# ScalarE's store wait and the first activation loads at the start of the output phase

### Which function is being tuned?

```python
def peer(h, w_query, sub_keys, u_tab, v_tab):
    ...
    eidx = jnp.take_along_axis(cidx, pos, axis=-1)
    gate = jax.nn.softmax(best, axis=-1)
    def one(args):
        xb, ib, gb = args
        act = jax.nn.gelu(jnp.einsum('td,thkd->thk', xb, u_tab[ib]), approximate=False) * gb.astype(xb.dtype)
        return jnp.einsum('thk,thkd->td', act, v_tab[ib])
    ...
```

### Which lines change?

ScalarE's wait for all activation stores, ahead of the output phase's loop, is taken out. SyncE issues the loads of the activation tiles 2 and 3 ahead of its wait for the gate stores, each as soon as `a_ready` says that its buffer is free; in the loop the loads then begin with tile 4. The second gate tile keeps its place: in the loop, behind the waits for the gate stores and the activation stores.

```diff
@@ peer_tail_stage, block.sync
             def step(b, r):
-                if r + 2 < BATCHES:
+                if 4 <= r + 2 < BATCHES:
                     sp.wait_ge(a_ready, b + 1)
                     load_hidden(b + 2, r + 2)
@@
                 hidden_sync(k, sp, body * g0 + i, body * g0 + i)
                 store_gates(i)
+            for b in range(2, 4):
+                sp.wait_ge(a_ready, b - 1)
+                load_hidden(b, b)
             sp.wait_ge(stored[1], 16 * QUARTERS * rounds + 1)
             for i in range(2):
                 sp.wait_ge(k.hid_stored[i], 16 + 16 * (BATCHES // 2))
@@ peer_tail_stage, block.scalar
             hidden_scalar(k, act, BATCHES - 1, BATCHES - 1, lambda: high(0, 0))
-            for i in range(2):
-                act.wait_ge(k.hid_stored[i], 16 + 16 * (BATCHES // 2))
             each_step(act, step, 4 * SLOTS)
```

### Where does the old version spend its time?

How to read it: one execution, slowest core, us unless ns; L and a number is a source line. 1 busy time by engine, 2 the same in 40 slices (tenths; PEclk the granted TensorE clock), 3 DMA queues, 4 the chain that set the end, 5 groups by cost and what they waited for, 6 DMA issues and landing times. The chain is left out here.

```text
span 2925.8 us, 36529 instructions
## 1 busy us (share of the span) xinstructions
PE 2673.3 (91%) x13817; PEld 2176.6 (74%) x13821; DVE 1840.2 (63%) x3174; ACT 1065.9 (36%) x1682; POOL 1033.3 (35%) x494
## 2 busy tenths in 40 slices
PE   6897886989979999999997999999899979999999
PEld 3675774333357877778875899999899968888887
DVE  6958644111140627708855069998889967888888
ACT  2224642222332332126733333334455533333333
POOL 1223112222213334221132337887323233444442
PEclk8896897999969999998998999999999989999999
DMA  7730034999823434410042226787598799999995
GB/s 297 305 137 4 1 134 168 393 399 366 337 95 112 171 117 175 164 56 1 13 161 88 82 95 213 284 282 268 174 306 276 299 368 361 366 390 386 383 386 221
DMA packets 135610, 646.25 MB, mean 221 GB/s; under 512 B 21680, under 2 KB 22576, under 8 KB 91184
## 3 DMA queue, kind: packets, MB, share of 16 engines
q1 hardware_dynamic: 86512, 483.81, 44.1%
q0 software_dynamic: 48384, 158.38, 14.6%
q10 hardware_dynamic: 576, 2.27, 0.2%
HBM read 620.26 MB, written 75.50 MB: 238 GB/s over the span
## 5 line engine op out<-in xcount | busy, mean ns | idle before, releaser
L186 PE MATMUL psum<-h_hi,w_hi 128*128 128x384 f32 (+1 forms) x1808 | 672.9, 372 | 28.7 <-DVE h_lo L563 8.3
L187 PE MATMUL psum<-h_lo,w_hi 128*128 128x384 f32 (+1 forms) x1808 | 660.2, 365 | 0.0
L188 PE MATMUL psum<-h_hi,w_lo 128*128 128x384 f32 (+1 forms) x1808 | 659.0, 365 | 0.0
L167 POOL TENSOR_TENSOR w_lo<-ring,w_hi 128x2048 fp32r<-128x2048 f32 x64 | 302.8, 4731 | 744.7 <-ACT w_hi L160 704.6
L186 PEld LDWEIGHTS psum<-h_hi,w_hi 128*128 128x128 f32 x1808 | 347.6, 192 | 66.8 <-issue 24.3
L188 PEld LDWEIGHTS psum<-h_hi,w_lo 128*128 128x128 f32 x1808 | 346.5, 192 | 34.7
L187 PEld LDWEIGHTS psum<-h_lo,w_hi 128*128 128x128 f32 x1808 | 347.3, 192 | 33.4 <-issue 1.7
L2449 ACT ACTIVATE w_hi<-ring 128x2048 fp32r<-128x2048 f32 x127 | 242.5, 1910 | 219.8 <-PE psum L188 200.9
L186 PE MATMUL psum<-w_hi,a_hi 128*128 128x512 f32 x768 | 301.8, 393 | 19.5 <-DVE a_lo L2934 13.4
L187 PE MATMUL psum<-w_lo,a_hi 128*128 128x512 f32 x768 | 300.5, 391 | 0.0
L188 PE MATMUL psum<-w_hi,a_lo 128*128 128x512 f32 x768 | 300.4, 391 | 0.0
(11 more groups left out here) (483 smaller groups left out, 4633.9 us busy)
## 6 DMA issues: line engine op xcount, KB each, us to landing
ring<-in_weights SPq DMA_DIRECT2D x199, 1024.0 KB, 6.3
w_expert_in<-in_experts_in SPq DMA_DIRECT2D x32, 2048.0 KB
hid_dram<-hid_acts SPq DMA_DIRECT2D x64, 384.0 KB
gates_dram<-block_gates SPq DMA_DIRECT2D x24, 1024.0 KB
hid_tiles<-hid_dram SPq DMA_DIRECT2D x64, 384.0 KB
gate_tiles<-gates_dram SPq DMA_DIRECT2D x15, 1536.0 KB, 12.1
o<-in_ada_later SPq DMA_DIRECT2D x16, 1024.0 KB, 5.8
w_expert_down<-in_experts_down SPq DMA_DIRECT2D x16, 1024.0 KB
```

The source lines that it names most:

```text
L167: k.nc.gpsimd.tensor_tensor(lo, slot(k, n), hi.bitcast(F32), ALU.subtract).then_inc(k.w_ready, 1)
L186: k.nc.tensor.matmul(out, hi, x_hi, start=start, stop=False)
L187: k.nc.tensor.matmul(out, hi, x_lo, start=False, stop=False)
L188: return k.nc.tensor.matmul(out, lo, x_hi, start=False, stop=stop)
```

### How fast was the old version?

| | before |
|---|---|
| median of 3 executions | 2927.9 us |
| profiled execution, its own time | 2927.54 us |
| its span in the profile | 2925.8 us |
| PE busy | 2673.3 us (91%) |
| DVE busy | 1840.2 us (63%) |
| ACT busy | 1065.9 us (36%) |
| POOL busy | 1033.3 us (35%) |
| DMA, mean rate | 221 GB/s |

### What was expected?

TensorE was taken to bound the output phase. The terms 1.1 + 6.0 + 3 - 2, about 8 us off 2927.9 us, gave 2920 us, 8 times in 10 between 2914 and 2926.

### What happened to the run time?

New time over old: 0.9969, so close to no change.

| | before | after |
|---|---|---|
| median, same comparison (15 executions each) | 2924.26 us | 2912.72 us |
| ratio, 95% interval | 1 | 0.9969 (0.9955 to 0.9982) |
| profiled execution, its own time | 2927.54 us | 2917.75 us |
| its span | 2925.8 us | 2915.9 us |
| PE busy | 2673.3 us (91%) | 2674.7 us (92%) |

On the 2927.9 us known when the prediction was made, the ratio is 2918.8 us (2914.7 to 2922.6). Busy times have hardly moved: what has changed is waiting.

A forecast was written before the change was run, and what follows sets the result against it.

The forecast's parts named there:

- The two long idle stretches of TensorE, 13.4 us in front of batch 1 and 6.0 us in front of batch 3, are where the change acts: Output phase: TensorE's only two long gaps come from ScalarE's 17.4 us store wait and from tile 3 behind the gate tile.
- Batch 1 starts 10 us earlier, and most of that is only moved in front of batch 2: Without ScalarE's wait, batch 1 starts near 2378.2 instead of 2388.2; TensorE then idles some 8 us before batch 2.
- Tile 2 lands a little earlier, so batch 2 starts 1.1 us earlier: Tile 2, still queued behind stores and a weight tile, lands near 2390 against 2391.1; batch 2 starts near 2396.7, not 2397.85.
- The idle time in front of batch 2 costs 2 us of low clock: After idling some 8 us before batch 2, TensorE restarts at the low clock, an estimated loss of 2 us.
- Tile 3 ahead of the gate tile takes away the 6.0 us wait in front of batch 3, and the 3 us of low clock behind it: Tile 3 lands beside tile 2; batch 3 follows batch 2 near 2407 instead of 2412.3, saving 6.0 us and some 3 us.
- The strongest way to the other side, later tiles coming late on a full DMA: Second gate tile or later weights come late, TensorE gets gaps of 10 us or more in batches 4 to 8: 2930 us.

### Why was the prediction right in its sum and where its terms were off?

The prediction was 2920 us, 8 us off the time before, by these steps. The measured median of 2912.7 us lies just below the range of 2914 to 2926 us that was forecast; beside it the kernel before took 2924.3 us, 3.6 us less than the 2927.9 us that the forecast started from, and on that base the ratio gives 2918.8 us for the changed kernel. Whether the gain is over or under 0.3% is not settled: 0.31% and, repeated, 0.26%.

*The two long idle stretches of TensorE, 13.4 us in front of batch 1 and 6.0 us in front of batch 3, are where the change acts.* Right. Behind batch 3 both kernels keep TensorE busy and need the same time, 489.6 and 489.5 us.

*Batch 1 starts 10 us earlier, and most of that is only moved in front of batch 2.* Right, and shown: batch 1 started 9.6 us earlier, the wait in front of batch 2 grew from nothing to 8.9 us. With ScalarE's wait put back alone, the kernel kept a 14.1 us wait in front of batch 1 and still won 7.7 us between the gate phase's last GELU and the last matmul of the chain that ended last, against 6.8 us for the whole change.

*Tile 2 lands a little earlier, so batch 2 starts 1.1 us earlier.* Mis-sized. It was 0.25 us (28.70 against 28.95 us after the last GELU); from landing to batch 2's first matmul it took 6.7 us, as predicted. Issuing the load 10.1 us earlier brought its landing forward by 0.2 us: the transfers ahead of it in SyncE's queue were the same. With the load put ahead of the last activation store and a weight tile as well, it landed 3.9 us earlier. The Trainium skill, "DMA: Bandwidth & Descriptors", section "Queues, rings and completion order", says that each DMA engine takes a queue's descriptors in ring order; these landings agree.

*The idle time in front of batch 2 costs 2 us of low clock.* Somewhat too small: batch 2 took 11.07 us instead of 8.44, at granted clock 0.74 instead of 0.97, so 2.6 us; in a second trace of the same kernel it took 9.98 us.

*Tile 3 ahead of the gate tile takes away the 6.0 us wait in front of batch 3, and the 3 us of low clock behind it.* Right in kind and size: the wait is gone, and batch 3 took 8.20 us at granted clock 1.00 instead of 11.28 us at 0.73, 3.1 us less. This is the main cause of the measured gain. With tiles 2 and 3 put ahead of the second gate tile alone, everything else as before, the last matmul of that chain ended 8.9 us sooner after the last GELU in one trace and 7.0 us in another, and the timed ratios were 0.9990 (0.9975 to 1.0004) and 0.9978 (0.9967 to 0.9990); the whole change gave 6.8 and 7.6 us and ratios of 0.9969 (0.9955 to 0.9982) and 0.9974 (0.9961 to 0.9987). The traces give the order all of the gain; the timed intervals overlap and do not decide whether the rest of the change adds or costs anything.

The sum with the measured terms: 0.25 + 6.0 + 3.1 - 2.6 = 6.7 us, against 6.8 us read from the traces and 8 us predicted. The timed 0.31% is 9.1 us (5.3 to 13.2); both sums lie in it, and the excess over 6.8 us cannot be told from noise.

*The strongest way to the other side, later tiles coming late on a full DMA,* did not happen. From batch 2's start to batch 3's end the DMA rate rose to 405 to 410 GB/s, from 314 to 327 GB/s, and TensorE found the gate tile and the weights in time.

Removing ScalarE's wait alone gave 3.7 us in the trace and a ratio of 0.9987 (0.9974 to 0.9999). Hardly any of it is the earlier start: batch 3 started 0.8 us sooner, and ran 2.8 us faster because the low clock fell into batch 2, which then had to wait for tile 3 in any case. So the gains of the two parts, 3.7 us without the wait and 7.7 us with the loads moved and the wait kept, do not add up to the 6.8 us of both.

### What carries over to other kernels?

A wait that ends earlier is worth only what the next wait on the path leaves of it: before taking out a wait, here one of 17 us on ScalarE, look for the transfer that the next step needs, and for what stands ahead of it in its queue. Among loads issued on one queue, put the small one that is needed first ahead of the large one; here that order alone (384 KB ahead of 1.5 MB) won 8.9 and 7.0 us in two traces, and the whole change 6.8 and 7.6 us. Idle time of TensorE costs more than its length where the low clock behind it falls on the bounding path, and nothing more where the next step waits anyhow.

### What did the runs show of the hardware that was not expected?

Behind some short idle times the clock fell only after the work had begun again. In the changed kernel batch 1 starts at 2375.53 us, behind 3.8 us of idle time, and its first three matmuls run at the full clock; from 2376.33 the matmuls start 0.43 us apart, until 2379.71, and then 0.23 us apart. Two windows over these matmuls; columns: window, its length, busy us and (instructions) of PE, PEld, DVE, ACT and POOL, granted clock, DMA share, GB/s:

```profile
2375.50:2379.00 3.50, 3.47 (x10) 2.75 (x11) 1.23 (x2) 0.00 (x0) 0.88 (x1) 0.62 1.02 425
2379.00:2384.30 5.30, 5.30 (x23) 4.31 (x22) 0.00 (x0) 0.00 (x0) 0.66 (x1) 0.93 1.02 422
```

Each of the two granted clocks is a mean over a part at 2.4 GHz and a part at 1.2 GHz: from 2375.53 to 2376.33 it is 1.00, and from there to 2379.71 it is 0.50. With ScalarE's wait alone taken out (3.7 us of idle time), and in the changed kernel with tile 2's load put ahead of the last activation store (3.3 us), batch 1 began in the same way, with five and four matmuls at the full clock. In a second trace of the changed kernel, behind 4.2 us of idle time, the clock was low from batch 1's first matmul on, as it was behind the 13.4 and 6.0 us in the kernel before.

The length of the slow part is not in proportion to the idle time: behind 13.4 us of idle time batch 1 ran 1.5 us longer than the 8.2 us that a batch takes at the full clock, and behind 6.0 us batch 3 ran 3.1 us longer, both in the kernel before.
